# Reordering the first loads and the end of the projection, and splitting the first value weights and the key mask rows in an earlier stage, in a two-layer encoder trunk on eight cores

## The chip, the cores and the metric

The kernel runs on all 8 cores of one Trainium2 chip. Every core runs the same program on its own share of the queries, and no core waits for another. The time of a run is that of its slowest core, in microseconds (us) on the device. The profile shows one execution, and its page shows the slowest core of it, which is core 1.

## The reference, cut to what matters

Two layers over 2048 frames with 16 learned meta tokens ahead of them (2064 tokens, width 1024). Layer 0 is gated latent attention, layer 1 a gated short convolution. All data are 32-bit floats.

```
proj = h @ w_in                      # -> c_q (384), c_kv (256), k_rope (32), z (1024)
q    = rms_norm(c_q) @ w_uq          # 16 heads of 64 + 32; the 32 are turned by the position (rope)
c_kv = rms_norm(c_kv)
k, v = c_kv @ w_uk, c_kv @ w_uv      # k gets the turned k_rope beside it
o    = softmax(q k^T * scale, masked by 64-frame chunks) @ v
h    = layer_norm(alpha * h + (o * silu(z)) @ w_o)
h    = layer_norm(alpha * h + conv_mixer(h))
```

## The kernel before, in words

Each core takes two blocks of 128 queries, each with two tokens ahead of it for the convolution (260 columns, `OC`), and computes the latents `c_kv` and the rotary keys of all 2064 tokens for itself. There are four stages one behind the other: `stage_project`, `stage_attend`, `stage_halo`, `stage_mix`. The change touches the first two.

Products of full precision are made of three passes: each operand is split into a rounded part (`hi`) and the rest (`lo`), and `split_matmul` (L58 to L60) multiplies hi by hi, hi by lo and lo by hi. ScalarE (ACT) rounds a tile (L284), VectorE (DVE) subtracts it from the raw tile (L423, both inputs in SBUF), and TensorE (PE) waits for the rest.

**stage_project** works through 28 tiles of 128 rows by 1024 columns. Tile 0 holds the meta tokens, tiles 1 to 16 the frames (each gives the latents of 128 tokens: letter K on PE), tiles 17 to 27 are the weights of the core's own queries (letter W: W0 to W2 give `c_q`, W3 to W10 the gates `z`). Raw tiles have three buffers (`RAW1`), split ones two (`SPLIT1`): the rounding of tile i waits until PE is done with tile i-2, and the load of tile i until the split of tile i-3. The order of work of each engine is written out by hand in three strings, and an engine never leaves its order: `PROJECT_TENSOR` (K, W, T transposes, M mean of squares of `c_q`), `PROJECT_SCALAR` (H rounds a tile, Q squares and takes the latents, X rounds the core's own tokens, A sines, R and C square roots, T rounds transposed latents, Z gates by silu, G rounds `c_q`) and `PROJECT_VECTOR` (L rest of a tile, A one of six steps of the rotary angles, V and I variances and inverse roots, T, Q takes `c_q`, M, C inverse root of `c_q`, N, G). Numbers behind a letter count from 0 here: L3 the letter is the rest of tile 3, and lines of code are written with the word line or with three or four digits.

Ahead of the strings, SyncE (SP) issues loads in a fixed order; SP and ACT own one hardware queue each. The weights of the latents come in four parts (`wkv_in`), tiles 1 and 2 in halves. GpSimd (POOL) first fills constants, then spreads the frequencies over the tokens (lines 223 and 224, two arrays, `turns` and `quarter`), which the first angle step on DVE (line 435 and on) waits for. Later POOL computes the rest of the own tokens, scales the latents (line 241), turns the rotary keys, and splits the first weights of q and k.

**stage_attend** first makes the first head's q, two parts of its keys, and values, each by PE into one of three banks of a pool (`b_pool`): a bank is free when the split of what it held is done. ACT's first rounding (line 832) waits for POOL's turn of q (line 747), which waits for DVE (lines 974 and 975). The score matmuls (into `b_ring`) wait for the mask rows, which are rows 96 to 127 of the operands `k_hi` and `b_q_hi`: POOL copies them out of `room` with a rounding add of zero (line 76).

Of the kernel before, what the change touches and what calls it, by code (L numbers as in the profile page):

```python
# [5 lines left out]
F32 = mybir.dt.float32  # L6
# [76 lines left out]
WKV_PARTS, HALVED = 4, (1, 2)  # L83
GROUPED = [(0, 5), (5, 9), (9, 13), (13, KB)]
# [5 lines left out]
PROJECT_TENSOR = "KKKKKKKKKKKTKTKKTKTKKTWTWWWMTWTWTWTWTWTWTW"  # L90
PROJECT_SCALAR = "HHHQHQHQHQHQHQHQXAHRQXHQHRQHTQXHTQXHQHTRQHTQHQHTQHTHRHHCTZHTZHTZHTZGHTZHTZZTZ"
PROJECT_VECTOR = "LLLALALALALALAVLLILVLILTLTLVLTILTLLTVLQTILQLQMLTCLTNLTLTGLTLTT"


def stage_project(nc, own, ins):
    ident = own.ident
    with ExitStack() as ctx:
# [8 lines left out]
        kv, rope = sb("p_kv", [P, KB, KVR]), sb("p_rope", [P, KB, P])  # L106
        pos, ang = sb("p_pos", [P, KQ * OC], I32), sb("p_ang", [P, ANGLES])
# [5 lines left out]
        junk, turns, quarter = before[:, 0:KVL], before[:, KVL:KVL + ANGLES], before[:, KVL + ANGLES:KVL + 2 * ANGLES]  # L113
# [5 lines left out]
        EARLY_Z = KD - 2  # L119
        z_of = lambda m: xo_raw[:, m] if m < EARLY_Z else (qms, qrt)[m - EARLY_Z]  # L120
        sq = pos[:, :].bitcast(F32).rearrange("p (k t) -> p k t", t=OC)
# [27 lines left out]
        own_bank = lambda w: 1 + w if w < KQ else 4 + (w - KQ) % 2  # L149
# [58 lines left out]
        def _(pool):  # L208
# [8 lines left out]
            for n, a in enumerate((own.k_hi, own.k_lo)):  # L217
                nc.gpsimd.memset(a[MARKED].bitcast(F32), 0.0).then_inc(set_, 1)
                pool.wait_ge(set_, 8 + n)
            pool.wait_ge(const_in, 16 * 6)  # L220
            for n, to in enumerate((turns, quarter)):
# [3 lines left out]
                                        spun[:, 2 + n * ROPE:2 + (n + 1) * ROPE].rearrange("p (b c) -> p b c", b=1).to_broadcast([P, KB, ROPE]), ALU.add).then_inc(set_, 1)  # L225

# [30 lines left out]
            for n, (a, b) in enumerate(((x1, cos), (x2, sin), (x1, sin), (x2, cos))):  # L257
                nc.gpsimd.tensor_tensor(part(4 + n), a, b, ALU.mult).then_inc(roped, 1)
# [84 lines left out]
        def _(pe):  # L343
# [15 lines left out]
            def own_tile(w):  # L359
# [6 lines left out]
                if w >= KQ + 2:  # L366
                    pe.wait_ge(silued, w - KQ - 1)
# [1432 lines left out]
```

## Time and profile before

| | before |
|---|---|
| median of 2 runs (lowest, highest) | 623.6 us (623.43, 623.77) |
| the profiled execution | 623.71 us |
| its span on the slowest core (core 1) | 622.2 us |
| span of the eight cores | 615.4 to 622.2 us |
| busy on that core: PE, DVE, ACT, POOL | 577.5, 465.5, 390.4, 157.2 us |

The span runs from the first to the last instruction of a core; the 1.5 us between span and time lie around it. PE is busy for 93% of the span, but a busy PE is not PE at its peak: its clock is granted at one of two levels, 1.2 or 2.4 GHz, and the profile gives the mean of a stretch as a share of the higher one. Idle time of an engine that the end does not hang on costs nothing. Times in rows are from the span's start.

### The profile page before, as it was taken

Reading aid. Unit: us, or ns where it says so; the run is one execution under the profiler, and the core shown is the slowest. Engines: PE = TensorE matmul, PEld = TensorE weight load, DVE = VectorE, ACT = ScalarE, POOL = GpSimd, SP = SyncE. Lnnn points to the kernel's source line nnn. Section 1 sums busy time; section 2 is a strip of 40 time slices with the busy share of each in tenths; the row PEclk is TensorE's granted clock in tenths of the full one; section 3 lists DMA queues with packets and bytes.
Section 4 is the critical chain, followed back from the end, with each engine's and each line's share of the span. In section 5 each row is a group of like instructions: output and inputs, shape, how many; then the busy total and the mean of one; then the engine's idle time right before and its main releaser. Section 6 shows DMA issues by size and latency. Waiting matters only on the chain. (4 is left out here: it accounts for less than half of the span.)

```text
span 622.2 us, 13854 instructions; the slowest of 8 cores (615.4 to 622.2 us)
## 1 busy us (share of the span) xinstructions
PE 577.5 (93%) x4209; PEld 544.6 (88%) x4209; DVE 465.5 (75%) x852; ACT 390.4 (63%) x888; POOL 157.2 (25%) x153
## 2 busy tenths in 40 slices
PE   6899988799999999999999999879699899999992
PEld 5899988699999899999999999757498899999991
DVE  3666677468988988789978999834879685666765
ACT  4376745558868887688877888645345554444434
POOL 5216170454022123212122212512315300000042
PEclk8899998999999999999999999989999799999997
DMA  8566744301000100001000001058495055566501
GB/s 195 198 185 193 234 126 151 83 23 38 16 14 23 31 23 15 1 24 30 24 14 23 14 2 69 2 184 199 141 304 164 8 178 197 178 179 191 166 2 67
DMA packets 23239, 60.77 MB, mean 98 GB/s; under 512 B 3116, under 2 KB 11100, under 8 KB 22236
## 3 DMA queue, kind: packets, MB, share of 16 engines
q1 hardware_dynamic: 22736, 59.29, 31.2%
q10 hardware_dynamic: 432, 0.59, 0.4%
q8 instruction: 37, 0.61, 0.4%
q14 instruction: 34, 0.28, 0.1%
HBM read 55.51 MB, written 4.37 MB: 96 GB/s over the span
## 5 line engine op out<-in xcount | busy, mean ns | idle before, releaser
L804 ACT ACTIVATE room<-b_ring,neg_max 128x384 f32<-128x384 f32 (+2 forms) x128 | 74.5, 584 | 11.3 <-DVE neg_max L965 9.9
L58 PE MATMUL m_banks<-m_h_hi,m_w_hi 128*128 128x260 f32 x256 | 73.7, 288 | 2.7 <-DVE m_h_lo L1578 2.7
L60 PE MATMUL m_banks<-m_h_hi,m_w_lo 128*128 128x260 f32 x256 | 73.5, 287 | 0.0
L59 PE MATMUL m_banks<-m_h_lo,m_w_hi 128*128 128x260 f32 x256 | 73.4, 287 | 0.0
L962 DVE TENSOR_REDUCE b_cmax<-b_ring 128x1 f32<-128x384 f32 (+2 forms) x128 | 68.7, 553 | 2.2 <-PE b_ring L60 1.3
L910 PE MATMUL b_pool<-identity,room 128*128 128x128 f32 (+1 forms) x416 | 63.2, 273 | 2.3 <-DVE b_pt_lo L987 1.6
L423 DVE TENSOR_TENSOR p_tile_lo<-room,p_tile_hi 128x1024 fp32r<-128x1024 f32 (+2 forms) x30 | 37.2, 1246 | 28.2 <-ACT p_tile_hi L284 27.5
L747 POOL TENSOR_TENSOR spare<-spare,b_q_sines 32x260 f32<-32x260 f32 x16 | 11.8, 737 | 180.9 <-DVE spare L975 180.9
L910 PEld LDWEIGHTS b_pool<-identity,room 128*128 128x128 f32 (+1 forms) x416 | 48.2, 136 | 10.0 <-issue 5.4
L987 DVE TENSOR_TENSOR b_pt_lo<-b_pool,b_pt_hi 128x384 fp32r<-128x384 f32 x96 | 51.5, 551 | 5.2 <-ACT b_pt_hi L815 4.5
L815 ACT ACTIVATE b_pt_hi<-b_pool 128x384 fp32r<-128x384 f32 x96 | 45.3, 490 | 13.0 <-PE b_pool L910 12.4
L58 PEld LDWEIGHTS m_banks<-m_h_hi,m_w_hi 128*128 128x128 f32 x256 | 49.4, 193 | 3.1 <-issue 3.1
L284 ACT ACTIVATE p_tile_hi<-room 128x1024 fp32r<-128x1024 f32 (+2 forms) x30 | 29.1, 977 | 33.8 <-PE p_banks L60 33.8
L59 PEld LDWEIGHTS m_banks<-m_h_lo,m_w_hi 128*128 128x128 f32 x256 | 49.5, 193 | 0.0
L60 PEld LDWEIGHTS m_banks<-m_h_hi,m_w_lo 128*128 128x128 f32 x256 | 49.4, 193 | 0.0
L58 PE MATMUL b_ring<-k_hi,b_q_hi 128*128 128x384 f32 (+2 forms) x128 | 48.4, 378 | 0.7 <-DVE b_q_lo L982 0.5
L982 DVE TENSOR_TENSOR k_lo<-b_pool,k_hi 64x416 fp32r<-64x416 f32 (+1 forms) x80 | 46.6, 583 | 2.5 <-ACT k_hi L832 1.0
L58 PE MATMUL p_banks<-p_wkv_hi,p_tile_hi 128*128 128x288 f32 (+1 forms) x136 | 42.1, 310 | 6.5 <-DVE p_wkv_lo L428 3.2
L832 ACT ACTIVATE k_hi<-b_pool 64x416 fp32r<-64x416 f32 (+1 forms) x80 | 40.8, 510 | 10.5 <-PE b_pool L60 8.2
L1414 ACT ACTIVATE m_w_hi<-room 128x1024 fp32r<-128x1024 f32 x29 | 30.4, 1056 | 26.9 <-PE m_banks L60 26.9
L1561 DVE TENSOR_TENSOR m_w_lo<-room,m_w_hi 128x1024 fp32r<-128x1024 f32 x29 | 35.8, 1236 | 14.8 <-ACT m_w_hi L1414 14.8
L60 PE MATMUL b_ring<-k_hi,b_q_lo 128*128 128x384 f32 (+2 forms) x128 | 43.3, 339 | 0.0
(314 smaller groups left out, 1884.6 us busy)
## 6 DMA issues: line engine op xcount, KB each, us to landing
room<-w_mix SPq DMA_DIRECT2D x30, 512.0 KB, 4.3
m_raw<-w_mix SPq DMA_DIRECT2D x18, 512.0 KB, 4.2
room<-x_keys SPq DMA_DIRECT2D x14, 512.0 KB, 3.6
room<-w_own SPq DMA_DIRECT2D x11, 512.0 KB, 3.7
spare<-w_uq SPq DMA_DIRECT2D x16, 192.0 KB, 2.4
latents<-p_kv SPq DMA_DIRECT2D x3, 512.0 KB, 5.2
room<-unit_weights SPq DMA_DIRECT2D x2, 768.0 KB, 9.7
spare<-w_kv SPq DMA_DIRECT2D x4, 288.0 KB, 6.8
```

The costliest lines, as they stand in the source:

```text
L58: nc.tensor.matmul(out, w_hi, x_hi, start=start, stop=False)
L59: nc.tensor.matmul(out, w_hi, x_lo, start=False, stop=False)
L60: return nc.tensor.matmul(out, w_lo, x_hi, start=False, stop=stop)
L423: nc.vector.tensor_tensor(t_lo[:, i % SPLIT1, cols], raw[:, i % RAW1, cols], t_hi[:, i % SPLIT1, cols].bitcast(F32), ALU.subtract).then_in ...
L804: nc.scalar.activation(p[:, at:at + w], ring[:, n % RING, 0:w], ACT.Exp, bias=own.nmax[:, u, h:h + 1], accum_out=own.csum[:, u, h, x:x + 1 ...
L815: nc.scalar.activation(to, of, ACT.Copy).then_inc(pt_hi_done, 1)
L832: nc.scalar.activation(to, of, ACT.Copy).then_inc(up_hi, 1)
L910: last = nc.tensor.transpose(bank[0:keys, c * P:c * P + P], p[:, at + c0:at + c0 + keys], ident[:, :])
L962: nc.vector.tensor_reduce(cmax[:, unit % 2, x:x + 1], ring[:, n % RING, 0:w], AX, ALU.max).then_inc(m_step, 1)
L982: nc.vector.tensor_tensor(to, of, hi.bitcast(F32), ALU.subtract).then_inc(up_split, 1)
L987: nc.vector.tensor_tensor(to, of, hi.bitcast(F32), ALU.subtract).then_inc(pt_split, 1)
L1561: nc.vector.tensor_tensor(w_lo[:, w % SPLIT4], raw[w % RAW4], w_hi[:, w % SPLIT4].bitcast(F32), ALU.subtract).then_inc(w_split, 1)
```

## The change

It does the following, in the order of the code.

- SP now issues all first loads, in one queue: tile 0, the four parts of the latents' weights, tile 1, the three constants of the angles, tile 2. Before, ACT's queue carried tiles 0 and 1, and the constants came behind tile 2 with three others (two gains and the identity), which now come behind tile 6. The angle steps and POOL wait for three constants instead of six, and the first angle step for `turns` alone.
- The core's own tokens come in four loads behind tiles 5 to 8, not in one behind tile 6.
- The mask rows of the keys are loaded behind tile 4 into rows of `kv` that are not yet in use, and POOL copies them to `k_hi` (two instructions) right after it has spread the frequencies. The fill of `k_hi` with zeros goes. The mask rows of q come first in stage_attend, and POOL copies only those there.
- The first value weights are loaded behind tile 24 (once the rotary keys have read the sines) and split by POOL behind those of q and k, at the end of stage_project. In stage_attend POOL begins with the first turn of q.
- The gates use four PSUM banks instead of two. The squares that only feed a sum are written to PSUM instead of SBUF.
- The three strings change at their end: on PE, T comes ahead of M; on ACT, roundings of tiles (H) come ahead of C and Z; on DVE, L comes ahead of I, and T and L ahead of M and C.

```diff
+EARLY_Z = KD - 3
-PROJECT_TENSOR = "KKKKKKKKKKKTKTKKTKTKKTWTWWWMTWTWTWTWTWTWTW"
-PROJECT_SCALAR = "HHHQHQHQHQHQHQHQXAHRQXHQHRQHTQXHTQXHQHTRQHTQHQHTQHTHRHHCTZHTZHTZHTZGHTZHTZZTZ"
-PROJECT_VECTOR = "LLLALALALALALAVLLILVLILTLTLVLTILTLLTVLQTILQLQMLTCLTNLTLTGLTLTT"
+PROJECT_TENSOR = "KKKKKKKKKKKTKTKKTKTKKTWTWWWTMWTWTWTWTWTWTW"
+PROJECT_SCALAR = "HHHQHQHQHQHQHQHQXAHRQXHQHRQHTQXHTQXHQHTRQHTQHQHTQHTHRHHTHTCZHTZZHTZGHTZHTZTZZ"
+PROJECT_VECTOR = "LLLALALALALALAVLLILVLILTLTLVLTILTLLTVLQTLQILQLTMLTCLTNLTGLTLTT"
...
+        k_marks = kv.rearrange("p b c -> p (b c)")[MARKED, 8 * KVR:8 * KVR + T]
...
+        junk = banks[:, 5, 0:KVL]
...
-        own_bank = lambda w: 1 + w if w < KQ else 4 + (w - KQ) % 2
+        own_bank = lambda w: 1 + w if w < KQ else (4, 5, 1, 2)[(w - KQ) % 4]
...
         def _(sp):
+            sp.dma_start(raw[:, 0, 0:width(0)], tile_source(0)).then_inc(tile_in[0], 16)
             for n, of in enumerate(WKV):
                 sp.dma_start(wkv_raw[:, of], ins["w_kv"][:, of]).then_inc(wkv_in[n], 16)
...
+            for i in HALVED:
+                if i == 2:
+                    sp.dma_start(pos_own, ins["pos_own"].to_broadcast([P, OC])).then_inc(const_in, 16)
+                    sp.dma_start(pos_keys, ins["pos_keys"]).then_inc(const_in, 16)
+                    sp.dma_start(spun[:, :], ins["spun"]).then_inc(const_in, 16)
+                for j in range(tile_parts(i)):
+                    cols = part_cols(i, j)
+                    sp.dma_start(raw[:, i, cols], tile_source(i)[:, cols]).then_inc(landed(i, j)[0], 16)
             for i in range(RAW1, tiles):
                 sp.wait_ge(tile_split, parts_till(i - RAW1 + 1))
                 sp.dma_start(raw[:, i % RAW1, 0:width(i)], tile_source(i)).then_inc(tile_in[i % RAW1], 16)
+                if i == 4:
+                    sp.dma_start(k_marks, ins["k_marks"]).then_inc(own.marks_in, 16)
+                if 5 <= i < 9:
+                    sp.dma_start(xo_raw[:, XO_PARTS[i - 5]], ins["x_own"][:, XO_PARTS[i - 5]]).then_inc(xo_in, 16)
                 if i == 6:
-                    sp.dma_start(xo_raw[:, :, :], ins["x_own"]).then_inc(xo_in, 16)
+                    sp.dma_start(own.gkv[:, :], ins["gain_kv"]).then_inc(xo_in, 16)
+                    sp.dma_start(gq[:, :], ins["gain_q"]).then_inc(xo_in, 16)
+                    sp.dma_start(ident[:, :], ins["ident"]).then_inc(xo_in, 16)
...
+                if i == 24:
+                    sp.wait_ge(roped, 4)
+                    sp.dma_start(wv_raw, ins["w_uv"][0]).then_inc(own.first_in, 16)
...
         def _(pool):
...
-            for n, a in enumerate((own.k_hi, own.k_lo)):
-                nc.gpsimd.memset(a[MARKED].bitcast(F32), 0.0).then_inc(set_, 1)
-                pool.wait_ge(set_, 8 + n)
-            pool.wait_ge(const_in, 16 * 6)
+            nc.gpsimd.memset(own.k_lo[MARKED].bitcast(F32), 0.0).then_inc(set_, 1)
+            pool.wait_ge(set_, 8)
+            pool.wait_ge(const_in, 48)
...
+            pool.wait_ge(own.marks_in, 16)
+            for e in range(2):
+                pool.wait_ge(set_, 12 + e)
+                round_hi(nc, own.k_hi[MARKED, e], k_marks, own.zero[MARKED, 0:1]).then_inc(set_, 1)
+            pool.wait_ge(set_, 14)
...
-            pool.wait_ge(own.first_in, 32)
-            for n, k in enumerate("qk"):
...
+            pool.wait_ge(own.first_in, 48)
+            for n, (k, of) in enumerate((("q", own.w_raw["q"]), ("k", own.w_raw["k"]), ("v", wv_raw))):
...
         def _(act):
-            act.dma_start(raw[:, 0, 0:width(0)], tile_source(0)).then_inc(tile_in[0], 16)
-            for j in range(tile_parts(1)):
-                cols = part_cols(1, j)
-                act.dma_start(raw[:, 1, cols], tile_source(1)[:, cols]).then_inc(landed(1, j)[0], 16)
...
+                elif w == KQ:
+                    pe.wait_ge(squared, KB)
+                if w >= KQ + 4:
+                    pe.wait_ge(silued, w - KQ - 3)
...
                 if n == 0:
-                    dve.wait_ge(const_in, 16 * 6)
-                    dve.wait_ge(set_, 13)
+                    dve.wait_ge(const_in, 48)
+                    dve.wait_ge(set_, 10)
...
                 elif n == 1:
+                    dve.wait_ge(set_, 12)
...
 # stage_attend, POOL
+            turn(0)
             none = zero[:, 0:1].to_broadcast([P, VSLOTS * 2 * VH])
-
             nc.gpsimd.tensor_tensor(v[:, 0].rearrange("p h d -> p (h d)"), none, none, ALU.add).then_inc(set_, 1)
             pool.wait_ge(set_, 1)
             nc.gpsimd.memset(q_lo[MARKED].bitcast(F32), 0.0).then_inc(marked, 1)
             pool.wait_ge(marked, 1)
...
+            pool.wait_ge(own.marks_in, 32)
+            for e in range(2):
+                round_hi(nc, q_hi[MARKED, e], q_marks, zero[MARKED, 0:1]).then_inc(marked, 1)
+                pool.wait_ge(marked, 2 + e)
...
-                if n == 2:
-                    pool.wait_ge(marks_in, 32)
-                    for e in range(2):
-                        round_hi(nc, own.k_hi[MARKED, e], k_marks, zero[MARKED, 0:1]).then_inc(marked, 1)
-                        pool.wait_ge(marked, 2 + 2 * e)
-                        round_hi(nc, q_hi[MARKED, e], q_marks, zero[MARKED, 0:1]).then_inc(marked, 1)
-                        pool.wait_ge(marked, 3 + 2 * e)
```

## Rows read from the trace of the kernel before

**Rows 1.** What PE waited for, 0 to 140 us: total, times, longest (us).

```profile
PE p_banks L58 <- DVE p_tile_lo L423: 5.8, 4, 2.5
...
PE b_pool L58 <- POOL b_wv_lo L762: 2.5, 1, 2.5
```

**Rows 2.** PE's timeline: start, length, line, tiles; in brackets idle before, releaser.

```profile
8.96 0.40 PE L58 MATMUL p_banks<-p_wkv_hi,p_tile_hi 128*16 128x288 f32 x1 [3.23 <-DVE p_wkv_lo L428]
...
22.83 0.58 PE L58 MATMUL p_banks<-p_wkv_hi,p_tile_hi 128*128 128x288 f32 x1 [2.49 <-DVE p_tile_lo L423]
...
30.67 0.30 PE L58 MATMUL p_banks<-p_wkv_hi,p_tile_hi 128*128 128x288 f32 x1
```

**Rows 3.** DVE's timeline: rest of tile 2, first angle step, rest of tile 5.

```profile
14.78 1.29 DVE L423 TENSOR_TENSOR p_tile_lo<-room,p_tile_hi 128x512 fp32r<-128x512 f32 x2 [0.72 <-ACT p_tile_hi L284]
...
19.34 0.30 DVE L435 TENSOR_SCALAR p_ang<-p_pos 128x260 f32<-128x260 int32 x1 [3.27 <-POOL p_rope L224]
...
28.89 1.23 DVE L423 TENSOR_TENSOR p_tile_lo<-room,p_tile_hi 128x1024 fp32r<-128x1024 f32 x1 [1.22 <-ACT p_tile_hi L284]
```

**Rows 4.** ACT's timeline: the fourth part of the latents' weights.

```profile
11.31 0.68 ACT L288 ACTIVATE p_wkv_hi<-spare 128x576 fp32r<-128x576 f32 x1 [0.87 <-DMA spare<-w_kv]
```

**Rows 5.** Windows: PE, PEld, DVE, ACT, POOL busy, PEclk, DMA share, GB/s.

```profile
0.00:5.00 5.00, 3.27 (x15) 3.30 (x16) 0.00 (x0) 0.00 (x0) 4.02 (x12) 1.00 0.52 120
5.00:10.00 5.00, 1.77 (x10) 1.22 (x9) 1.72 (x3) 2.98 (x5) 4.31 (x2) 0.88 0.99 261
```

**Rows 6.** POOL's groups, 15 to 20 us: instructions | busy, mean ns | idle before.

```profile
L224 POOL TENSOR_TENSOR p_rope<-zero,p_spun 128x544 f32<-128x544 f32 x2 | 2.2, 1088 | 0.0
L223 POOL TENSOR_TENSOR p_rope<-zero,p_spun 128x260 f32<-128x260 f32 x2 | 1.3, 660 | 6.4 <-DMA identity<-ident 6.4
```

**Rows 7.** DMA issues, 0 to 30 us: count, size, median us to landing.

```profile
room<-x_keys SPq DMA_DIRECT2D x5, 512.0 KB, 6.0
```

**Rows 8.** POOL's groups in stage_attend, 115 to 135 us.

```profile
L76 POOL TENSOR_TENSOR k_hi<-room,zero 32x2064 fp32r<-32x2064 f32 x2 | 7.3, 3626 | 0.3 <-POOL b_wv_lo L762 0.2
...
L762 POOL TENSOR_TENSOR b_wv_lo<-spare,b_wv_hi 128x512 fp32r<-128x512 f32 x1 | 1.3, 1261 | 0.1
...
L76 POOL TENSOR_TENSOR b_wv_hi<-spare,zero 128x512 fp32r<-128x512 f32 x1 | 1.0, 1039 | 0.2 <-POOL spare L747 0.2
```

**Rows 9.** Timelines of POOL and DVE where two meet; last, L1000 alone.

```profile
48.01 1.04 POOL L241 TENSOR_TENSOR p_kv<-p_kv,p_stats 128x512 f32<-128x512 f32 x1
48.30 1.84 DVE L423 TENSOR_TENSOR p_tile_lo<-room,p_tile_hi 128x1024 fp32r<-128x1024 f32 x1 [0.22 <-ACT p_tile_hi L284]
...
388.52 3.60 POOL L76 TENSOR_TENSOR b_v<-spare,zero 128x2048 fp32r<-128x2048 f32 x1 [6.97 <-DMA spare<-w_uk_t]
389.30 2.97 DVE L1000 TENSOR_TENSOR o<-spare 64x128 f32<-64x128 f32 x1
...
164.25 0.28 DVE L1000 TENSOR_TENSOR o<-spare 64x128 f32<-64x128 f32 x1
```

**Rows 10.** DVE's and PE's timelines at the projection's end.

```profile
91.17 1.76 DVE L459 RECIPROCAL spare<-spare 128x260 f32<-128x260 f32 x1
94.91 0.43 DVE L462 SCALAR_TENSOR_TENSOR spare<-spare 128x260 f32<-128x260 f32 x1
...
96.99 0.36 PE L58 MATMUL p_banks<-p_xo_hi,p_tile_hi 128*128 128x260 f32 x1 [1.80 <-DVE p_tile_lo L423]
...
101.82 0.36 PE L58 MATMUL p_banks<-p_xo_hi,p_tile_hi 128*128 128x260 f32 x1
...
105.13 0.37 PE L58 MATMUL p_banks<-p_xo_hi,p_tile_hi 128*128 128x260 f32 x1
```

**Rows 11.** ACT's and PE's timelines at the start of stage_attend.

```profile
119.66 1.28 ACT L832 ACT_TABLE_LOAD   x1 [4.24 <-POOL spare L747]
...
123.78 0.36 PE L58 MATMUL b_pool<-b_wv_hi,lat_hi 128*128 128x256 f32 x1 [0.43 <-DVE k_lo L982]
```

**Rows 12.** The window 120 to 130 us on core 2 (columns as rows 5).

```profile
120.00:130.00 10.00, 7.45 (x43) 7.14 (x44) 4.46 (x8) 4.47 (x11) 9.37 (x5) 0.66 0.11 20
```

More of the change, by code:

```diff
@@ L112, in stage_project @@
         before = rope.rearrange("p b c -> p (b c)")
-        junk, turns, quarter = before[:, 0:KVL], before[:, KVL:KVL + ANGLES], before[:, KVL + ANGLES:KVL + 2 * ANGLES]
+        turns, quarter = before[:, 0:ANGLES], before[:, ANGLES:2 * ANGLES]
+        k_marks = kv.rearrange("p b c -> p (b c)")[MARKED, 8 * KVR:8 * KVR + T]
         free = own.spare[:, (KQ + KKV) * P:]
@@ L405, in _ @@
             pe.wait_ge(set_, 3)
-            keep_clock(nc, banks[:, 5, 0:P], means[:, :], means[:, :], 9)
+            keep_clock(nc, banks[:, 4, 0:P], means[:, :], means[:, :], 9)
             for letter, n in numbered(PROJECT_TENSOR):
@@ L648, in stage_attend @@
         qf, qs, o_b = own.spare[:, at:at + OC], sb("b_q_sines", [P, OC]), own.spare[:, PAIRS * KVL:SPARE]
-        w_hi = {**own.w_hi, "v": sb("b_wv_hi", [P, WEIGHT_WIDTH["v"]], F32R)}
-        w_lo = {**own.w_lo, "v": sb("b_wv_lo", [P, WEIGHT_WIDTH["v"]], F32R)}
+        w_hi, w_lo = own.w_hi, own.w_lo
         cmax, zero = sb("b_cmax", [P, 2, PARTS]), own.zero
@@ L654, in stage_attend @@
         ob = ctx.enter_context(nc.psum_tensor("b_o_ps", [P, 512], F32))
-        w_in, marks_in = {k: sem(f"w{k}_in") for k in "qkv"}, sem("marks_in")
+        w_in = {k: sem(f"w{k}_in") for k in "qkv"}
         set_, w_hi_done, w_split, marked = sem("set"), own.w_hi_done, own.w_split, sem("marked")
@@ L672, in stage_attend @@
         ql_bank = ring[0:HROWS, SCORES % RING, 0:KVL]
-        k_marks, q_marks = (own.room[MARKED, n * T:n * T + w] for n, w in ((0, T), (1, OC)))
+        q_marks = own.room[MARKED, 0:OC]
         hi_count = [2 if kind == "k" else len(value_slots(i)) if kind == "v" else 1 for kind, i, _ in UPS]
@@ L718, in _ @@
         def _(sp):
+            sp.dma_start(q_marks, ins["q_marks"]).then_inc(own.marks_in, 16)
             for n, (kind, i) in enumerate(WEIGHTS):
@@ L725, in _ @@
                 sp.dma_start(w_raw[kind][:, :], ins["w_u" + kind][i]).then_inc(w_in[kind], 16)
-                if (kind, i) == ("v", 0):
-                    sp.dma_start(k_marks, ins["k_marks"]).then_inc(marks_in, 16)
-                    sp.dma_start(q_marks, ins["q_marks"]).then_inc(marks_in, 16)
             sp.wait_ge(w_split, len(WEIGHTS))
@@ L732, in _ @@
             sp.wait_ge(up_split, hi_done(UP_AT["q", HEADS - 1, 0]))
-            sp.wait_ge(own.late_zs_out, 32)
+            sp.wait_ge(own.late_zs_out, 16 * (KD - EARLY_Z))
             sp.dma_start(own.spare[:, 0:PAIRS * KVL], ins["w_uk_t"]).then_inc(own.uk_in, 16)
@@ L737, in _, with turn @@
         def _(pool):
+            def turn(i):
+                pool.wait_ge(q_scaled, 2 * (i + 1))
+                nc.gpsimd.tensor_tensor(qf[ROPED, :], qf[ROPED, :], qs[ROPED, :], ALU.add).then_inc(q_turned, 1)
+                pool.wait_ge(q_turned, i + 1)
+            turn(0)
             none = zero[:, 0:1].to_broadcast([P, VSLOTS * 2 * VH])
@@ L1699, in program @@
             own.k_hi, own.k_lo = sb(attention, "k_hi", [P, 2, T], F32R), sb(attention, "k_lo", [P, 2, T], F32R)
+            own.marks_in = attention.enter_context(nc.semaphore("marks_in"))
             own.spare, own.uk_in = sb(attention, "spare", [P, SPARE]), attention.enter_context(nc.semaphore("first_uk_in"))
@@ L1707, in program @@
                 own.zero = sb(queries, "zero", [P, 1])
-                own.w_hi, own.w_lo = ({k: sb(queries, f"w{k}_{part}", [P, WEIGHT_WIDTH[k]], F32R) for k in "qk"} for part in ("hi", "lo"))
+                own.w_hi, own.w_lo = ({k: sb(queries, f"w{k}_{part}", [P, WEIGHT_WIDTH[k]], F32R) for k in "qkv"} for part in ("hi", "lo"))
                 own.w_hi_done, own.w_split = (queries.enter_context(nc.semaphore(n)) for n in ("weights_hi_done", "weights_split"))
```

50 lines of the change are left out of this document (18 added, 32 removed).

## The prediction, made before the change was run

> **What bounds the kernel now.** I read the page first: PE is busy for 93% of the span, so time comes or goes where PE stands idle or at the low clock. The table of what PE waited for in the first 140 us names the places [rows 1]: 5.8 us on rests of tiles (four waits, the longest 2.5), and 2.5 us on the first value weights. To these come the 3.23 us ahead of the first product and, from PE's timeline, the 2.49 us ahead of tile 3 [rows 2]. No wait on a gate (silu) is among them, so four banks instead of two give nothing by themselves.
>
> Tile 3's wait is DVE's: its first angle step stood 3.27 us behind POOL, which waited for constants, and the rest of tile 3 stands behind that step in DVE's order [rows 3, 6]. From that step to the end of the rest of tile 5, 19.34 to 30.12 us, DVE idles 1.22 us and works 9.56 [rows 3]. PE begins tile 5 at 30.67 [rows 2], half a microsecond later. So DVE, not the loads, paces the first ten tiles as soon as it has angle steps to do, and nothing there has slack for more than about a microsecond.
>
> **The first loads.** In the window 0 to 5 us the DMA moved 120 GB/s, in 5 to 10 us 261 [rows 5]: 0.60 and 1.31 MB. In the new order the meta tile and the four weight parts, 64 + 4 x 288 KB or 1.25 MB, are ahead of all else, so the last is through at 5 + 0.65/0.261 = 7.5 us, landed near 8, where ACT took it at 11.31 [rows 4]. Tile 1 follows at 9.5, the constants at 10.2 (landed 11), tile 2 at 12.3. PE begins near 7.1 instead of 8.96 and, bound by the splits of the four parts, is about 2 us ahead at tile 1. The rest of tile 2 is done near 14.5 instead of 16.07 (14.78 + 1.29, rows 3).
>
> POOL spreads the frequencies in four instructions of 3.5 us in all [rows 6], now from 11.2. The first two free the first angle step at about 13; the other two meet DVE's work and push it by about 1 us. I put that step at 15.5 instead of 19.34. With DVE's 9.56 us behind it, the rest of tile 5 is done at 25.1 and PE begins it at 25.6: **5.1 us gained**, if nothing else came in.
>
> **The mask rows.** Something does. The two copies to `k_hi`, 3.63 us each and 7.25 together [rows 8], now run on POOL as soon as the mask rows have landed. They are issued behind tile 4, which waits for the rest of tile 1 (about 11.5); a tile of that stretch takes 6.0 us to land [rows 7], so they land near 17.5, in the middle of the angle steps. In their old place DVE read its data from PSUM. Here both inputs of nearly every DVE instruction lie in SBUF, and the trace shows what that means [rows 9]. A subtraction that met a POOL instruction of 1.04 us took 1.84 us instead of 1.23 [rows 3, 9]: it began 0.29 us into it, and 48.30 + 1.84 - 1.23 = 48.91, 0.14 us before POOL's end. An addition of 0.28 us that met a POOL copy of 3.60 us took 2.97 us; it too came free 0.13 us before POOL's end. So DVE stands still for as long as POOL's instruction lasts, and the two alternate: POOL's second copy gets in behind one DVE instruction. This adds 2 x 3.5 = 7.0 us to DVE's chain, plus some 0.2 for the handing over. The rest of tile 5 is then done at 32.3; as PE will have stood idle for 2 to 5 us once or twice and run at the low clock after that, as it did from 22.83 (that first product took 0.58, the one at 30.67 took 0.30, rows 2), I put its tile 5 at 32.9 against 30.67: **2.2 us lost**.
>
> The Trainium skill, page SBUF — State Buffer, section Who interferes with whom, says that a DVE instruction with two inputs in SBUF and a GpSimd instruction that reads SBUF take a shared port by an exclusive lock: whichever comes first holds it for its whole length, and the other is blocked, not slowed. By that the sum is the one above, 625.5 us; by a port whose bandwidth is shared it would be the 620.6 of the second rival below.
>
> The bounds of this term: nothing blocked, -5.1. DVE's first angle step no earlier than before: 19.34 + 9.56 + 7.2 + 0.6 = 36.7, +6.0. I take +2.2, because it uses the measured lengths of both and an instruction of the same kind and length was seen to block.
>
> **The end of the projection**, in times of before. The rest of tile 20 (W3) no longer waits for the inverse roots (0.8 us back), so these, and with them POOL's scaling and rotary work, come 1.9 us later. M gets its squares hardly sooner; T fills the wait. W4 begins about 0.9 us earlier. PE's 1.80 us wait ahead of W6 (96.99) goes, since the rest of its tile no longer stands behind C, the inverse root of `c_q` [rows 10]. But C now stands behind that rest, which waits for the end of W4 (90.4): rest 91.6 to 93.0, T to 93.8, then C. Its 4.2 us (91.17 to 95.34) end at 98.0. The rest of the next tile follows C, and meets POOL's split of the value weights, new here (1.04 and 1.26 us, rows 8): it is done at 100.2, where PE wants it at 97.35. So a wait of 2.9 us ahead of W7 takes the place of 1.8 ahead of W6. W7 starts at 100.3 instead of 101.82, 1.5 us sooner; but after those 1.80 us PE ran at the low clock, and that cost is in the 101.82: W6 and a transposition took 4.83 us (96.99 to 101.82), the next pair 3.31 (to 105.13, rows 10). If the clock falls again, the same 1.5 us are lost, and nothing is left. Ends: -1.5 and 0; I take -0.4, nearer to the fall that these rows show.
>
> **stage_attend.** The split value weights let PE begin values 2.5 us sooner [rows 1], for 0.7 us of work. Then it needs a bank that is free when the keys are split, and that chain is as before: DVE's product, POOL's turn, ACT's table load at 119.66, then q, then two key parts, to 123.78 [rows 11]. POOL's turn was not held up by the work that is now behind it: it waited for DVE. So the wait of 2.5 and the one of 0.43 become one of 3.0, worth 0.0 (ends -0.2 and +1.5, a clock fall). Between there and the scores PE has products without a gap (the table of its waits has no other there), so the mask rows were not late, and copying them early frees nothing.
>
> **At nothing:** the zero fill of `k_hi` (POOL waits for constants behind it); three constants and four token loads moved behind tiles 5 to 8 (SP waits there for splits; tokens are wanted some 10 us later); the wait of SP for the rotary keys at tile 24 (tile 25 is wanted about 5 us after); squares written to PSUM (no row shows ACT doing so; 0.1 us more or less on each of 17 would lie in ACT's idle time).
>
> **Sum.** The profiled execution took 623.7 us, 0.1 above the median: 623.7 + 2.2 - 0.4 + 0.0 = **625.5**. The other cores meet the same chain, so the slowest is no luckier.
>
> **Rivals.**
> 1. *The copies cost nothing*, because the mask rows land so early or late that they meet DVE idle. For it: the same copies harmed nothing where they stood. Against it: DVE's 9.56 of 10.78 us. 623.7 - 5.1 - 0.4 = 618.2. Chance 0.13.
> 2. *POOL slows DVE but does not stop it.* Reading 1.84 against 1.23 as a factor of 1.5, 7.25 us of POOL cost DVE 2.4: tile 5 at 28.0, 623.7 - 2.7 - 0.4 = 620.6. Against it: the 2.97 us. Chance 0.15.
> 3. *Slower still, by the clock in stage_attend.* The one longer idle stretch drops it: on core 2 it was granted 0.66 in that stretch already [rows 12]. At the 1.5 us of the fall above: 627.0. It decides if the granted clock of the slowest core falls there. Against it: the idle time there hardly changes, 3.0 us in one piece against 2.5 and 0.43. Chance 0.10.
> 4. *One queue does not bring the loads in order:* PE starts at about 8.96 again, the angle chain 1.8 us later: 627.3. Chance 0.06.
>
> My forecast keeps 0.56, with 623 to 627 as its own range. The range of 8 in 10 takes in the second rival's upper part and the third and fourth: 619.5 to 628. A measurement of this kernel tells about 2%, 12.5 us, from no change; no case reaches that: faster 0.01, same 0.98, slower 0.01.
>
> **What would show it.** Two POOL rows of 3.6 us on `k_hi` between 16 and 27 us, DVE rows of over 3 us beside them, PE waits of over 2 us on rests of tiles 3 to 5, PE's tile 5 at 32 to 34 us; one wait near 3 us ahead of W7; 7.4 us from the first q product to the second group of values, as now. PE's tile 5 before 29 us would prove the main step wrong.

## The result, and the profile after

| | before | after |
|---|---|---|
| median of the runs timed side by side | 624.27 us (10 runs) | 630.61 us (11 runs) |
| ratio, 95% interval | 1 | 1.0102 [1.0085, 1.012] |
| profiled execution; its slowest core | 623.71 us; core 1, 622.2 | 632.46 us; core 5, 630.9 |
| tile 5 on PE, median of eight cores | 29.0 us | 35.7 us |
| first q product, median of eight cores | 114.8 us | 120.7 us |
| first score product, median of eight cores | 132.9 us | 139.1 us |

The change makes the kernel slower by 1.0%, 6.3 us, where 1.8 were forecast; within the 2% that counts as the same, but outside the range. In some executions the cores of one half of the chip ran at a lower clock, whatever the kernel: the ratios leave these out (g1 below is left with one run and has no ratio, g4 with three), while a median may hold some. The table says where: 6.7 us are lost by tile 5, and hardly anything is won or lost behind it. What PE waited for up to 132 us on core 5 (the table of [rows 1]; total, times, longest):

```profile
PE p_banks L58 <- DVE p_tile_lo L438: 13.9, 5, 6.2
PE b_pool L58 <- DVE k_lo L992: 3.0, 1, 3.0
PE p_banks L58 <- DVE p_wkv_lo L443: 1.8, 2, 1.6
...
PE p_banks L406 <- POOL p_kv L257: 0.6, 1, 0.6
```

The rests of tiles grew from 5.8 us to 13.9. PE's timeline on that core has the long pieces (start, length, line, tiles; in brackets the idle time before and its releaser): the first products of tile 4, tile 5, W7, and the second group of values in stage_attend.

```profile
32.44 0.58 PE L58 MATMUL p_banks<-p_wkv_hi,p_tile_hi 128*128 128x288 f32 x1 [6.23 <-DVE p_tile_lo L438]
...
38.23 0.29 PE L58 MATMUL p_banks<-p_wkv_hi,p_tile_hi 128*128 128x288 f32 x1
...
108.19 0.36 PE L58 MATMUL p_banks<-p_xo_hi,p_tile_hi 128*128 128x260 f32 x1 [3.47 <-DVE p_tile_lo L438]
...
130.24 0.55 PE L58 MATMUL b_pool<-wv_hi,lat_hi 128*128 128x256 f32 x1 [3.01 <-DVE k_lo L992]
```

Tile 4 not only begins after 6.23 us of idle time, it also takes 5.79 us (32.44 to 38.23) where a tile at the higher clock takes 3.20. DVE's and POOL's timelines of the same core show what held it:

```profile
19.30 0.29 DVE L450 TENSOR_SCALAR p_ang<-p_pos 128x260 f32<-128x260 int32 x1
...
22.55 4.42 DVE L458 SCALAR_TENSOR_TENSOR p_rope<-p_ang,p_rope 128x804 f32<-128x804 f32 x1
27.08 3.82 DVE L459 TENSOR_SCALAR p_rope<-p_rope 128x804 f32<-128x804 f32 x1
31.07 1.23 DVE L438 TENSOR_TENSOR p_tile_lo<-room,p_tile_hi 128x1024 fp32r<-128x1024 f32 x1 [0.17 <-DVE p_rope L459]
...
34.48 1.23 DVE L438 TENSOR_TENSOR p_tile_lo<-room,p_tile_hi 128x1024 fp32r<-128x1024 f32 x1 [0.17 <-DVE p_ang L462]
```

```profile
14.44 0.62 POOL L233 TENSOR_TENSOR p_rope<-zero,p_spun 128x260 f32<-128x260 f32 x1 [8.66 <-DMA p_spun<-spun]
...
21.90 8.56 POOL L76 TENSOR_TENSOR k_hi<-p_kv,zero 32x2064 fp32r<-32x2064 f32 x2 [4.17 <-DMA p_kv<-k_marks]
```

The two copies cover 21.90 to 30.46 us. DVE's two instructions inside take 4.42 and 3.82 us; alone they take 0.99 and 0.58. The second ends 0.44 us after POOL's second copy: its own 0.58 us less the 0.14 of [rows 9]. On each of the eight cores two DVE rows in a row grow to 3.8 to 4.5 us like this. Which two depends on when the mask rows land: on four cores (0, 2, 3, 7) the first is the rest of tile 3, and there PE waits 2.5 to 4.9 us ahead of tile 3 already.

The other half of the story is the first row of DVE: the first angle step at 19.30 us, on this core no earlier than the 19.34 of core 1 before [rows 3]. ACT's timeline has the loads behind it, the fourth weight part and the two halves of tile 2:

```profile
10.00 0.69 ACT L299 ACTIVATE p_wkv_hi<-spare 128x576 fp32r<-128x576 f32 x1 [0.52 <-DMA spare<-w_kv]
...
16.55 0.63 ACT L295 ACTIVATE p_tile_hi<-room 128x512 fp32r<-128x512 f32 x1 [4.54 <-DMA room<-x_keys]
17.96 0.63 ACT L295 ACTIVATE p_tile_hi<-room 128x512 fp32r<-128x512 f32 x1 [0.78 <-DMA room<-x_keys]
```

The windows of that stretch (columns as [rows 5]) show why:

```profile
7.50:10.00 2.50, 2.28 (x10) 1.09 (x11) 1.18 (x2) 1.36 (x2) 0.00 (x0) 1.00 1.06 300
10.00:12.50 2.50, 2.50 (x17) 1.58 (x16) 2.05 (x4) 1.84 (x3) 0.00 (x0) 1.00 0.90 135
12.50:15.00 2.50, 2.50 (x21) 2.50 (x20) 0.31 (x1) 0.00 (x0) 0.56 (x1) 1.00 1.02 266
```

From 10 to 12.5 us the DMA engines were nearly as busy (0.90) as beside it and moved half as much. This core is the extreme: in the same window the other seven moved 175 to 314 GB/s. The DMA's view of the first two windows counts the packets:

```profile
DMA packets 442, 0.75 MB, mean 300 GB/s; under 512 B 59, under 2 KB 117, under 8 KB 442
...
DMA packets 434, 0.34 MB, mean 135 GB/s; under 512 B 253, under 2 KB 323, under 8 KB 434
```

A packet cost 16 x 2.5 x 1.06 / 442 = 0.096 us of an engine in the first and 16 x 2.5 x 0.90 / 434 = 0.083 us in the second, though its mean size fell from 1.7 to 0.8 KB. So in these two windows a packet of half the size cost nearly the same. The three constants arrive in many small packets, and they stand ahead of tile 2. The Trainium skill, page DMA: Bandwidth & Descriptors, section Specifications, says that a transfer needs 512 bytes or more to run at the full rate; the trace agrees, with 253 of 434 packets below that in the window of 135 GB/s.

### The profile page after: what moved, and what is told of

Its sections match the earlier page's. It is cut to its first block and busy times, and to the rows that moved or that the text cites. A ratio compares the mean times of both kernels' runs of the same rounds, so it can differ in the third digit from the quotient of the medians.

```text
span 630.9 us, 13860 instructions; the slowest of 8 cores (623.2 to 630.9 us)
## 1 busy us (share of the span) xinstructions
PE 578.5 (92%) x4209; PEld 544.0 (86%) x4209; DVE 473.2 (75%) x852; ACT 391.4 (62%) x888; POOL 156.3 (25%) x152
## 5 line engine op out<-in xcount | busy, mean ns | idle before, releaser
L58 PE MATMUL p_banks<-p_wkv_hi,p_tile_hi 128*128 128x288 f32 (+1 forms) x136 | 42.6, 314 | 12.3 <-DVE p_tile_lo L438 10.5
L825 ACT ACTIVATE b_pt_hi<-b_pool 128x384 fp32r<-128x384 f32 x96 | 45.3, 491 | 13.2 <-PE b_pool L920 12.5
L1571 DVE TENSOR_TENSOR m_w_lo<-room,m_w_hi 128x1024 fp32r<-128x1024 f32 x29 | 35.8, 1236 | 14.3 <-ACT m_w_hi L1424 14.3
```

Of the source, the lines that this page charges most:

```text
L58: nc.tensor.matmul(out, w_hi, x_hi, start=start, stop=False)
L825: nc.scalar.activation(to, of, ACT.Copy).then_inc(pt_hi_done, 1)
L1571: nc.vector.tensor_tensor(w_lo[:, w % SPLIT4], raw[w % RAW4], w_hi[:, w % SPLIT4].bitcast(F32), ALU.subtract).then_inc(w_split, 1)
```

## The experiments

Each kernel was timed in turns with the kernel before on the same chip, and the ratio is to that; the four groups (names in e, f, g1 to g3, g4) had 632.7, 623.8, 631.3 and 624.8 us for the kernel before, so times of different groups aren't compared.

### Taking the copies away: e1_marks_back

```diff
 # stage_project, SP and POOL
-                if i == 4:
-                    sp.dma_start(k_marks, ins["k_marks"]).then_inc(own.marks_in, 16)
...
-                round_hi(nc, own.k_hi[MARKED, e], k_marks, own.zero[MARKED, 0:1]).then_inc(set_, 1)
 # stage_attend, POOL
+                round_hi(nc, own.k_hi[MARKED, e], k_marks, zero[MARKED, 0:1]).then_inc(marked, 1)
```

> The changed kernel, with the mask rows of the keys loaded and copied in stage_attend again (loaded there ahead of those of q, copied by POOL to k_hi in turn with those of q). All else of the change stays. Theory (the lock): in the changed kernel DVE's two instructions at 22.55 and 27.08 us took 4.42 and 3.82 us instead of 0.99 and 0.58 beside the two copies, 6.7 us more, and PE's tile 5 began at 38.2 us. Without the copies DVE does the same work from the same first angle step (19.3 us), so PE's tile 5 begins at 30 to 31 us and the time falls by 6.5 to 8 us, to about 623 (622 to 625), level with the kernel before. Rival (the loss lies in the late first loads, in the end of the projection or in stage_attend): tile 5 moves by 2 us at most, the time stays at 628 to 631.

Ratio 0.9987 [0.9965, 1.0008]: 1.15 points, some 7 us, less than the change. On the eight cores tile 5 began at 26.5 to 28.2 us, 2 to 4 us earlier than expected, as the first angle step came at 16.4 us in the median and not at 19.3. DVE's two instructions (core 5):

```profile
20.29 0.99 DVE L449 SCALAR_TENSOR_TENSOR p_rope<-p_ang,p_rope 128x804 f32<-128x804 f32 x1
21.38 0.58 DVE L450 TENSOR_SCALAR p_rope<-p_rope 128x804 f32<-128x804 f32 x1
```

The copies are the whole loss. The rest of the change is level with the kernel before. It puts tile 5 at 27.2 us (median), 1.8 earlier than the 29.0 of before, and yet the first q product comes at 114.9 against 114.8. The lead is gone by tile 16 (67.1 us against 67.3), and no wait took it: from 27 to 67 us PE on core 5 is busy for all 40.00 us, but at a granted clock of 0.86, where the kernel before had 1.00. From 37 to 42 us that core has 0.81, a product every 0.148 us instead of 0.133:

```profile
37.00:42.00 5.00, 5.00 (x36) 5.00 (x35) 1.91 (x5) 4.76 (x10) 1.17 (x1) 0.81 0.39 115
```

So it was the clock of this execution that took the lead, and these two traces can't say what the lead is worth. The trace of f2, further below, can: it has the same first loads and orders up to 90 us, and a clock of 1.00 there. It leads by 1.4 us at tile 5 (27.6), 1.3 at tile 16 (66.0) and 0.9 at the first q product (113.9; medians).

### One part alone on the kernel before: g3_marks_alone

The edit is the opposite of the one above, on the kernel before: load behind tile 4, two copies behind the spread of the frequencies, and in stage_attend only the copies for q.

> The kernel before, with one part of the change alone: the mask rows of the keys loaded behind tile 4 and copied by POOL right behind the spread of the frequencies. Theory (the copies hold DVE for their length, 7 us, wherever the angle steps stand, and the low clock after PE's long wait adds 1.5 to 2.6 us): the first angle step at 18 to 19.5 us as in the kernel before, two DVE rows of 3.8 to 4.5 us, PE's tile 5 at 36 to 38 us, ratio 1.011 to 1.015. Rival (the loss needs the other parts: alone the copies find DVE waiting): ratio 1.004 or less.

Ratio 1.0117 [1.0079, 1.0156], first angle step at 18.3 to 19.5 us, tile 5 at 35.3 to 38.7. On core 1:

```profile
22.41 4.42 DVE L453 SCALAR_TENSOR_TENSOR p_rope<-p_ang,p_rope 128x804 f32<-128x804 f32 x1
26.94 3.82 DVE L454 TENSOR_SCALAR p_rope<-p_rope 128x804 f32<-128x804 f32 x1
```

The copies cost the same 4.42 and 3.82 us without any other part, and the full loss.

### Reading or only writing: e3_fill_not_copy

```diff
-                round_hi(nc, own.k_hi[MARKED, e], k_marks, own.zero[MARKED, 0:1]).then_inc(set_, 1)
+                nc.gpsimd.memset(own.k_hi[MARKED].bitcast(F32), 0.0).then_inc(set_, 1)
```

> The changed kernel, with the two POOL copies of the key mask rows replaced by two fills of the same tile with zeros, of about the same length on POOL (3.54 us each, as the fill of k_lo took at 2.24 us), at the same place and behind the same load. It leaves out the mask of the keys. Theory (the copies lock DVE out because they read SBUF as an input): DVE's two instructions beside the fills take 0.99 and 0.58 us as alone, PE's tile 5 begins at 30 to 31 us, time 622 to 625. Rival (POOL at work at all, or its writes, hold DVE up, or the load of the mask rows does): DVE rows of over 3 us as before, or tile 5 still past 36 us, time 629 to 632.

This kernel leaves out the mask of the keys. Ratio 1.0006 [0.9981, 1.003], tile 5 at 27.4 to 31.6 us (median 30.1, between the 27.2 without copies and the 35.7 with them). Core 0, DVE and then POOL:

```profile
20.85 0.99 DVE L458 SCALAR_TENSOR_TENSOR p_rope<-p_ang,p_rope 128x804 f32<-128x804 f32 x1
21.95 2.83 DVE L459 TENSOR_SCALAR p_rope<-p_rope 128x804 f32<-128x804 f32 x1
24.95 1.23 DVE L438 TENSOR_TENSOR p_tile_lo<-room,p_tile_hi 128x1024 fp32r<-128x1024 f32 x1 [0.17 <-DVE p_rope L459]
```

```profile
20.80 7.47 POOL L240 MEMSET k_hi<- 32x4128 f32 x2 [4.97 <-DMA p_kv<-k_marks]
```

Half of the expectation missed. Beside a fill an instruction with two inputs in SBUF runs at its own length (0.99), and so do the rests of tiles (1.23 under the second fill). But the TENSOR_SCALAR, with one input, waits for the first fill (2.83 instead of 0.58; 1.34 to 3.35 on the eight cores). The same section of the Trainium skill as in the prediction (page SBUF — State Buffer, Who interferes with whom) says just this: two inputs collide only with a GpSimd instruction that reads, and `tensor_scalar` can run in a mode that takes both shared ports. The trace agrees on both.

### The first loads: e2_two_queues and f4_consts_behind_tile2

```diff
 # e2, on the changed kernel: ACT's queue carries tiles 0 and 1 again; SP's the weights, tile 2, then the constants
+            act.dma_start(raw[:, 0, 0:width(0)], tile_source(0)).then_inc(tile_in[0], 16)
...
 # f4, on e1: the three constants behind both halves of tile 2
-                if i == 2:
-                    sp.dma_start(pos_own, ...)
...
+            sp.dma_start(pos_own, ...)
```

> The changed kernel, with the first loads in two queues again: ACT's queue carries tiles 0 and 1, SP's the four weight parts, tile 2 and then the three constants of the angles. Mask rows early, gates, value weights and strings stay as changed. Theory (the DMA engines were full in either order, 0.9 to 1.06 of their time from 2.5 to 17.5 us, so the order of the queue moves no landing of tile 2 by much): first angle step at 18.5 to 19.5 us, PE's tile 5 at 37 to 39 us, time 629 to 632, the same as the changed kernel. Rival (one queue feeds the DMA engines worse than two): the rest of tile 2 is done 2 us or more earlier than the 19.4 of the changed kernel, and the time falls by 2 to 4 us, to 627.

Ratio 1.0095 [1.006, 1.0129], first angle step at 16.9 to 18.0 us, tile 5 at 34.6 to 37.3: the same as the change. ACT takes tile 1 near 11.9 us instead of 10.7, and tile 2 at 14.2 against 14.3 (medians). But on all eight cores ACT now waits there for PE's tile 0 and not for the load. The edit does two things, two queues and the constants behind tile 2, so the load of tile 2 is no longer what is late, and this run can't tell which of the two did it.

> The changed kernel without the early mask rows, and with the three constants of the angles loaded behind tile 2, not ahead of it. Theory (small packets: in the changed kernel 10 to 12.5 us moved 135 GB/s at 0.90 of the DMA engines, with 253 of 434 packets under 512 bytes, against 266 to 300 GB/s in the windows beside it, so the 171 KB of constants cost tile 2 about 1.3 us, not the 0.65 us of their bytes): ACT takes tile 2 at 12 to 13 us on most cores instead of 13.0 to 15.1, and the constants come 1.5 to 2.5 us later, so the first angle step comes at 17.5 to 19 us and the time is that of the kernel before, ratio 0.998 to 1.002. Rival (tile 2 is late because the queue is served unevenly, some engines being a megabyte behind others): tile 2 is taken at 13 us or later on most cores whatever stands ahead of it.

Ratio 1.0006 [0.9988, 1.0024]. ACT takes tile 2 at 12.7 to 13.8 us (median 13.3), by the number closer to the rival. But what it waited for decides (core 5, ACT, and the window from 10 us):

```profile
12.72 1.15 ACT L287 ACTIVATE p_tile_hi<-room 128x512 fp32r<-128x512 f32 x2 [1.02 <-PE p_banks L60]
```

```profile
10.00:12.50 2.50, 2.50 (x18) 1.64 (x17) 2.40 (x4) 1.70 (x3) 0.00 (x0) 1.00 0.93 270
```

On all eight cores it is PE's tile 0 (the split tiles have two buffers), no longer the load, for which ACT waited 1.1 to 4.5 us on seven of eight cores in the changed kernel; on core 6 alone the second half of tile 2 still waits 0.96 us for its load. So with one queue kept the constants did hold tile 2 back: ACT took it at 14.3 us in the changed kernel and in f2, on the same chip as f4, and at 13.6 in e1 (medians). That they did so by their packets is argued from core 5, whose window moves 270 GB/s instead of 135; over the eight cores it moves 207 to 344 instead of 135 to 314. The kernel gains nothing by it: the first angle step comes at 16.8 us (median; not at 17.5 or later as expected, and 16.8 in f2 with the constants ahead), and tile 5 at 28.3.

### DVE's order, and where a lead goes: f1_angles_later, f2_weights_at_once, f3_both

```diff
 # f1, on e1
-PROJECT_SCALAR = "HHHQHQHQHQHQHQHQXAHRQX...
+PROJECT_SCALAR = "HHHQHQHQHQHQHQHQXHARQX...
-PROJECT_VECTOR = "LLLALALALALALAVLLILVL...
+PROJECT_VECTOR = "LLLLALALALALALAVLILVL...
 # f2, on e1
-            pool.wait_ge(own.first_in, 48)
+            pool.wait_ge(own.first_in, 32)
...
+                if k == "v":
+                    pool.wait_ge(own.first_in, 48)
```

> The changed kernel without the early mask rows (as in the run that put them back), and with DVE's six angle steps one tile later in its order (LLLLALALALALALAV instead of LLLALALALALALAVL; ACT takes its tile ahead of the sines). Theory (after the copies are gone, DVE's order is what is left between the loads and PE: the rest of tile 3 stands behind the first angle step, 1.8 us of work that is free to wait): PE's wait of 1.1 to 1.8 us ahead of tile 3 goes, tile 5 starts 1.5 to 2 us earlier, at 25 to 26 us instead of 26.5 to 28, and the time falls by 1 to 2 us against that kernel, ratio to the kernel before 0.995 to 0.998. Rival (tile 3 comes too late from the loads, or the lead is lost by the end of the projection, as the lead of the early loads was): tile 5 at 26.5 us or later, or earlier and the first q product no earlier; ratio 0.998 to 1.001.

Ratio 1.0015 [1.0002, 1.0029], at the rival's end and a little beyond it. The wait ahead of tile 3 went, tile 5 came at 25.1 to 27.2 us, and then, on every core, this (core 5):

```profile
43.75 0.58 PE L58 MATMUL p_banks<-p_wkv_hi,p_tile_hi 128*128 128x288 f32 x1 [2.29 <-DVE p_tile_lo L429]
```

ACT has the sines, a table load of 1.28 us and roots in a row there; the sines now come later, as they wait for DVE's last angle step, and the rounding of the next tile stands behind all of it in ACT's order. That takes back the 1.5 us by which this kernel leads f2, the next one, at tile 5: tile 16 comes at 66.3 us against 66.0, the first q product at 113.6 against 113.9 (medians). Why the ratio is above that of f2 all the same isn't shown.

> The changed kernel without the early mask rows, and with POOL's splits of the first weights of q and k waiting for their own two loads only (32), not for the value weights too (48, waited for ahead of their own split). Theory (the wait for the value weights pushes the splits of q and k, four POOL instructions of 3.4 us together, into the inverse root of c_q, which takes 4.7 us instead of 3.4 and the rest of W7's tile 1.81 instead of 1.23): the splits run 2 to 3 us earlier, the inverse root takes less than 4.2 us, the wait ahead of W7 falls from 3.0 to 3.5 us to 2 to 2.5, ratio to the kernel before 0.996 to 0.999. Rival (the splits only meet other DVE work, or the clock takes the gain): wait ahead of W7 at 3 us or more, ratio 0.998 to 1.001.

Ratio 0.9981 [0.997, 0.9993], in the range; but the step named for it was wrong: the wait ahead of W7 stayed at 3.3 to 3.7 us. The ratio doesn't differ from the 0.9987 of e1 by more than the intervals allow, so no gain of this edit is shown. DVE's four instructions of the inverse root (core 5):

```profile
93.09 1.76 DVE L468 RECIPROCAL spare<-spare 128x260 f32<-128x260 f32 x1
94.95 1.02 DVE L469 TENSOR_TENSOR spare<-spare 128x260 f32<-128x260 f32 x1
96.09 1.07 DVE L470 SCALAR_TENSOR_TENSOR spare<-spare 128x260 f32<-128x260 f32 x1
97.27 1.30 DVE L471 SCALAR_TENSOR_TENSOR spare<-spare 128x260 f32<-128x260 f32 x1
```

The splits started 1.8 us ahead of the inverse root (91.3 us) instead of 0.2 (92.2 in e1, the same core). Five of the six still ran beside it, and it now took 5.5 us instead of the 4.7 of the changed kernel.

> The edits of the two kernels ahead of this one together. Theory (two waits at different places): the gains add up, 2.5 to 3.5 us against the changed kernel without early mask rows, ratio to the kernel before 0.993 to 0.996. Rival (one takes the place of the other, or the low clock behind the waits that are left takes it back): ratio 0.996 to 1.000.

Ratio 1.0003 [0.9989, 1.0017], with a wait of 2.3 us near 45 us and one of 3.4 to 3.7 ahead of W7 on every core. What f1 loses is not made up.

### The splits out of the way: g1_splits_apart, g4_splits_apart_again, g2_all

```diff
 # on e1, POOL: q and k ahead of the last scaling, v once c_q is normed
             scale(2)
+            pool.wait_ge(own.first_in, 32)
+            split_first(0, "q", own.w_raw["q"])
+            split_first(1, "k", own.w_raw["k"])
             scale(3)
...
             pool.wait_ge(own.first_in, 48)
...
+            pool.wait_ge(cq_done, 2 * KQ)
+            split_first(2, "v", wv_raw)
```

> The changed kernel without the early mask rows, and with POOL's splits of the first weights taken out of the way of the inverse root of c_q: those of q and k come ahead of the fourth scaling of the latents (POOL stands idle there for 14 us), that of v waits until c_q is normed. Theory (the wait ahead of W7 is the inverse root, which takes 4.7 to 5.5 us beside POOL's splits; starting the splits earlier, as in the run before, only moved more of them into it): the inverse root takes 3.3 to 3.6 us, the wait ahead of W7 falls from 3.3 to 3.6 us to 1.5 to 2.2, time 1 to 2.5 us less than the changed kernel without early mask rows, ratio to the kernel before 0.995 to 0.998. Rival (POOL's rotary products fill the place of the splits, or the wait moves to W8): waits ahead of W7 and W8 of 3 us or more together, ratio 0.998 to 1.001.

> The same kernel as g1_splits_apart, timed once more, since its first timing gave no interval. Theory (the wait ahead of W7 is 1.55 us on every core instead of 3.3 to 3.6): ratio to the kernel before 0.994 to 0.998, below the 0.9987 [0.9965, 1.0008] of the changed kernel without early mask rows. Rival (what is saved there is lost to the clock later on): ratio 0.998 to 1.001.

The first timing gave medians of 627.99 us against 631.25 and no interval; the second a ratio of **0.994 [0.9919, 0.9961]**, 0.6% below the kernel before and below the 0.9987 [0.9965, 1.0008] of e1, which is of another group. The inverse root has its own length again, 3.4 us, with no row of POOL beside it, and the wait ahead of W7 is 1.5 to 1.6 us on every core (core 5 of the second; the last row is POOL's split of the value weights). From tile 16 to the first q product the second takes 45.4 us where f2 takes 47.9 (medians), and from 67 to 115 us its granted clock is 1.00 on all eight cores, in f2 0.93 to 1.00:

```profile
92.55 0.43 DVE L473 TENSOR_TENSOR spare<-spare 128x260 f32<-128x260 f32 x1
93.09 0.43 DVE L474 SCALAR_TENSOR_TENSOR spare<-spare 128x260 f32<-128x260 f32 x1
93.64 0.43 DVE L475 SCALAR_TENSOR_TENSOR spare<-spare 128x260 f32<-128x260 f32 x1
```

```profile
95.72 0.36 PE L58 MATMUL p_banks<-p_xo_hi,p_tile_hi 128*128 128x260 f32 x1 [1.46 <-DVE p_tile_lo L435]
```

```profile
97.49 1.89 POOL L76 TENSOR_TENSOR wv_hi<-p_ang,zero 128x512 fp32r<-128x512 f32 x1 [8.60 <-DVE spare L515]
```

> The kernel ahead of this one, with the constants behind tile 2 and DVE's angle steps one tile later, and with ACT's order mended where the lead of the later angle steps was lost (a wait of 2.3 us near 45 us: ACT does sines, a table load and roots in a row, 4 us in all; a rounding of a tile is put between, and DVE's rest of that tile ahead of its inverse roots). Theory (a lead is kept only where no engine's order makes PE wait behind it): tile 5 at 25 to 26.5 us, the wait at 45 us under 1 us, the last tile of the latents 1.5 us earlier than in the kernel before (65 to 66 us), ratio 0.991 to 0.995. Rival (the next row in ACT's or DVE's order takes the lead back): a wait of 1.5 us or more between 30 and 70 us, ratio 0.995 to 0.999.

Ratio 0.996 [0.9937, 0.9984], not below the kernel without the angle edits: the rival. Tile 5 came at 25.8 to 27.6 us (25 to 26.5 expected). The wait near 45 us went and another came (1.7 to 1.9 us on every core), a transposition behind POOL's first scaling (core 5, PE and POOL):

```profile
48.83 0.41 PE L402 MATMUL p_banks<-identity,p_kv 128*128 128x128 f32 x2 [1.77 <-POOL p_kv L249]
```

```profile
44.76 1.32 POOL L238 TENSOR_TENSOR p_xo_lo<-p_xo_raw,p_xo_hi 128x520 fp32r<-128x520 f32 x1 [6.85 <-ACT p_xo_hi L313]
```

In POOL's order the scaling stands behind this rest of the own tokens, which waits 6.1 to 6.9 us on every core for ACT to round them, and ACT does that behind the tile that was put between. The inverse roots, also moved back, were done before (44.36 us).

### The written orders of before: e5_strings_back

The edit puts the three strings back and leaves the rest of the change.

> The changed kernel, with the three written orders of the engines put back to those of the kernel before. Theory (the end of the projection gained a little: from PE's tile 5 to the first q product the changed kernel took 84.7 us, the kernel before 85.7): the wait of 3.5 us ahead of W7 goes, one of 1.5 to 2.5 us ahead of W6 comes back, and the first q product comes 0 to 1.5 us later than in the changed kernel: time 630.5 to 632. Rival (the new orders cost time: the longer wait ahead of W7, followed by the low clock, is worse than what it replaced): the time falls by 1.5 us or more, to 629 or less.

Ratio 1.0083 [1.005, 1.0116] against 1.0095 of e2 in the same group: no difference that these runs can tell. The wait moved as expected, to the earlier tile, W6, with 2.2 to 2.9 us (here core 5; 1.5 to 2.5 expected) instead of 2.7 to 3.4 ahead of W7; the first q product came at 122.6 us (median), in e2 at 122.9.

```profile
104.21 0.36 PE L58 MATMUL p_banks<-p_xo_hi,p_tile_hi 128*128 128x260 f32 x1 [2.57 <-DVE p_tile_lo L438]
```

## Why the prediction was wrong, by its steps

- **The copies lock DVE out: right, with a reason too narrow.** 6.7 us more on two DVE rows (3.43 and 3.24) for the 7.0 of the sum, shown by taking the copies away (e1) and by doing them alone (g3). The prediction's reason, two inputs in SBUF, fits the first of these rows; the second has one input and stood still as well, and e3 shows that even a fill holds it. The mask rows landed at 21.9 us, not at 17.5, still among the angle steps. The rivals in which the copies cost nothing or only slow DVE fell.
- **The first loads: this step failed.** PE's first product of tile 0 came at 7.50 us (7.1 forecast; core 5, as what follows), but the fourth weight part was taken at 10.00 (8 forecast), POOL had the constants at 14.4 (11), tile 2 was taken at 16.55 and 17.96 (12.3), and the first angle step came at 19.30 on the slowest core, at 17.0 in the median of the eight: 0 and 2.0 us earlier than before, not 3.8. The loads were costed by bytes at 261 GB/s, the faster of the two windows read; the constants were costed as 0.65 us of bytes, and f4 shows that they held tile 2 back (13.3 us without them ahead, 14.3 with). What else made the loads late stays open: the fourth weight part, ahead of the constants, was late already. In this execution the slowest core is also the one whose first angle step came last. The fourth rival had the right consequence, an angle chain that starts later than forecast (1.5 us in the median, 3.8 on the slowest core; the rival said 1.8), without the cause it names: PE started near 7.5, not near 8.96, and two queues with the constants behind tile 2 brought no earlier angle step (17.2 in the median of e2).
- **The low clock after the wait: mis-sized.** Between the end of the rest of tile 5 (35.71 us) and PE's tile 5 (38.23) lie 2.5 us; the prediction had 0.6 (32.3 to 32.9). PE idled 6.23 us in one piece and ran nearly the whole next tile at the lower clock, a product every 0.24 us instead of 0.13. The kernel before was also read on core 1 alone, where PE waited 2.49 us ahead of tile 3 and began it at the low clock [rows 2]: tile 5 at 30.67 there, 29.0 in the median.
- Together: tile 5 was forecast 2.2 us later and came 6.7 later (medians). Of the 4.5 that are missing, 1.8 are the first loads (3.8 less 2.0). The other 2.7 lie between the first angle step and tile 5: it took 18.7 us in the median where 17.4 were forecast (1.3; 17.4 to 17.8 on the four cores that waited 2.5 us or more ahead of tile 3, 18.3 to 19.7 on the four with the long wait ahead of tile 4, where that tile then took 5.1 to 5.8 us), and before the change 9.9 in the median where core 1, the one that was read, took 11.3 (1.4).
- **The end of the projection: right within its bounds.** One wait of 3.47 us ahead of W7 (2.9 forecast; 2.7 to 3.5 on the eight cores); from tile 5 to the first q product 84.7 us on the slowest core after 85.7, 1.0 us won where 0.4 were forecast. The 0.4 counted on a fall of the clock after the wait. On the slowest core it did not fall: W7 and a transposition took 3.36 us (108.19 to 111.55), near the 3.31 of [rows 10]; on five cores they took 4.8 to 4.9. That four banks of gates give nothing by themselves was not tested by a run of its own. That this wait is POOL's splits in the inverse root was half seen: one of them was counted, and g4 shows that it was worth some 0.5% (0.994 after 0.9987, ratios of two groups).
- **stage_attend: right.** One wait of 3.01 us for 3.0, 7.3 us from the first q product to the second group of values (7.4), and 18.3 us from the first q product to the first scores in the median against 18.4. Copying the mask rows early freed nothing (18.3 in e1 too). The third rival, the clock falling there, did not come in the median.

## What to carry to other kernels

A GpSimd instruction with data in SBUF is not free work beside a VectorE chain that sets the pace: look for the stretch in which VectorE idles or reads PSUM, and put it there (in the kernel before, DVE's subtractions from PSUM took 0.69 us beside the two copies of 3.6 us, as they do alone); that was worth 1.1% for two copies and some 0.5% for a few splits. Cost the first loads by packets as well as by bytes, on all cores, and put small constants where no tile stands behind them. A lead won early is kept only if no engine's order makes PE wait again behind it: three kernels here (f1, f3, g2) brought tile 5 earlier and gained nothing, while f2, with no such new wait, kept 0.9 of its 1.4 us.

## What the runs showed of the hardware that was not expected

A fill by GpSimd, which reads nothing, held up a TENSOR_SCALAR of VectorE (2.83 us for 0.58) and not a SCALAR_TENSOR_TENSOR (0.99). The granted clock had a third level besides the two named at the start: 0.81 of the higher one, on core 5 of e1 for 126 us of the span. It shows in the traces of the first group (46 to 123 us per core in e2) and of g1 to g3, and in none of the kernel before, of the changed kernel, of f1 to f4 and of g4. The kernel before took 632.7 and 631.3 us in the groups with it, 623.8 and 624.8 in those without. It isn't a matter of the chip alone: g1 to g3 and g4 ran on the same chip. What brings it about isn't shown.

What stays open: whether the mask rows could be rounded by an engine that does not meet DVE was not tried, and what made the first loads late besides the constants was not found.
